# Expert weights of a mixture-of-experts trunk copied to bf16 in DRAM before their stage, and the slot-table scatters placed ahead of two weight loads

**Trace summary.** One profiled execution on the slowest core, in us unless ns is written; L12 is line 12 of the kernel. 1 busy time (PEld: TensorE's weight loads), 2 busy tenths in 40 slices (PEclk: granted clock), 3 DMA queues, 4 the chain that ended last, 5 costly groups with the idle time before them and its releaser, 6 DMA issues.

```text
span 2844.2 us, 42681 instructions; the slowest of 8 cores (2789.5 to 2844.2 us)
## 1 busy us (share of the span) xinstructions
PE 1963.9 (69%) x12518; PEld 1161.9 (41%) x12696; DVE 1212.1 (43%) x2518; ACT 1136.1 (40%) x2042; POOL 800.2 (28%) x999
## 2 busy tenths in 40 slices
PE   1368878787877677687786138983287887878860
PEld 0134444344333233233333017762265555555640
DVE  0255656566577267357455005665011111111127
ACT  1266666666544444343442116541122222222223
POOL 3043333332212321321122000024244444344410
PEclk9688989898998899898898569896698998999985
DMA  8975656524322521522432750007498988988959
GB/s 180 186 145 129 139 123 133 131 90 167 126 90 86 144 105 61 144 107 75 119 106 59 156 141 16 16 16 125 73 174 149 170 163 151 177 171 166 173 153 315
DMA packets 130032, 366.23 MB, mean 129 GB/s; under 512 B 34441, under 2 KB 57353, under 8 KB 107792
## 3 DMA queue, kind: packets, MB, share of 16 engines
q0 software_dynamic: 75552, 165.85, 34.0%
q1 hardware_dynamic: 45040, 164.09, 18.4%
q10 hardware_dynamic: 9216, 33.56, 3.5%
HBM read 567.83 MB, written 98.07 MB: 234 GB/s over the span
## 4 chain that ended last, share of the span: by engine, by line
PE 37%; DMA 24%; DVE 16%; issue 12%; ACT 4%; another core or an unknown queue 3%; POOL 2%; DVEq 1%; SPq 0%; ACTq 0%; POOLq 0%
DMA obuf<-s_ob,s_slots 10%; PE bank L510 9%; PE bank L490 6%; DVE s_cacc L1471 6%; PE bank L860 6%; PE bank L873 4%; DMA s_xTs<-xT_seq 3%; DMA x1s<-s_x1o 3%; PE bank L773 2%; PE bank L723 2%; DMA tab<-s_rec,s_desti 2%; POOL s_xTb L1991 2%; DVE s_Cm L1489 1%; DMA s_Wkv<-w_xkv 1%
## 5 line engine op out<-in xcount | busy, mean ns | idle before, releaser
L510 PE MATMUL bank<-s_wsb,s_xTb 128*128 128x512 bf16 x1492 | 360.5, 392 | 31.2 <-DMA s_wsb<-wst 15.9
L1471 DVE SCALAR_TENSOR_TENSOR s_cacc<-s_pre,s_convw,s_cacc 128x512 f32<-128x512 f32 x480 | 359.9, 750 | 35.1 <-DVE s_cacc L1471 0.9
L860 PE MATMUL bank<-s_xbT,s_wring 128*128 128x256 bf16 x3008 | 339.5, 274 | 2.3 <-ACT s_xbT L1284 1.5
L860 PEld LDWEIGHTS bank<-s_xbT,s_wring 128*128 128x128 bf16 x3008 | 295.7, 98 | 49.1 <-issue 4.1
L873 PE MATMUL bank<-s_wring,s_hgT 128*128 128x512 bf16 x705 | 205.0, 442 | 91.9 <-DVE s_hgT L1918 72.6
L1927 DVE COPY s_ob<-bank 128x512 f32<-128x512 f32 x94 | 65.0, 692 | 435.0 <-DMA obuf<-s_ob,s_slots 251.3
L1991 POOL TENSOR_SCALAR s_xTb<-s_xTs,s_gmix 128x512 bf16<-128x512 f32 x128 | 199.8, 1562 | 131.5 <-DMA s_xTs<-xT_seq 130.9
L510 PEld LDWEIGHTS bank<-s_wsb,s_xTb 128*128 128x128 bf16 x1536 | 147.6, 100 | 202.2 <-issue 52.7
L1461 DVE TENSOR_TENSOR s_pre<-bank,s_rbc 128x512 f32<-128x512 f32 x160 | 110.2, 689 | 269.1 <-PE bank L490 225.1
L510 PE MATMUL bank<-s_Wv,s_xTb 128*128 128x512 bf16 x747 | 188.2, 393 | 36.6 <-ACT s_vw L980 35.2
L958 ACT ACTIVATE s_cacc<-s_pre,s_convb,s_convw 128x512 f32<-128x512 f32 x160 | 129.7, 810 | 195.3 <-DVE s_pre L1461 195.1
(11 more groups left out here) (277 smaller groups left out, 3277.0 us busy)
## 6 DMA issues: line engine op xcount, KB each, us to landing
s_wsb<-wst SPq DMA_DIRECT2D x74, 1024.0 KB, 5.0
s_xt<-xseq ACTq DMA_DIRECT2D x64, 512.0 KB, 4.4
s_xTs<-xT_seq SPq DMA_DIRECT2D x128, 256.0 KB, 3.7
s_wring<-w1r POOLq DMA_DIRECT2D x32, 1024.0 KB
s_wring<-w3r POOLq DMA_DIRECT2D x32, 1024.0 KB
s_wring<-w2r POOLq DMA_DIRECT2D x32, 1024.0 KB
wst<-w_in POOLq DMA_DIRECT2D x16, 1024.0 KB, 12.4
s_wring<-obuf SPq DMA_DIRECT2D x16, 1024.0 KB, 13.7
```

Of the source, the lines that this page charges most:

```text
L510: ins = pe.matmul(bk[:], lhsT=xin(s)[:, kc, c * 128:(c + 1) * 128], rhs=w[:, kc, off:off + 512], start=kc == 0, stop=kc == 7)
L860: ins = pe.matmul(banks[2 * q + m][:, i * CAP:(i + 1) * CAP], lhsT=w[:, kc, fc * 128:(fc + 1) * 128], rhs=xbT[n % 2][:, kc, :], start=kc = ...
L1471: dve.scalar_tensor_tensor(out=cacc[n % 4][:], in0=pre[n % 4][:, j:j + 512], scalar=convw[:, ci, j:j + 1], in1=cacc[n % 4][:], op0=ALU.mul ...
```

**Old kernel.**

| | before |
|---|---|
| time, median of 3 runs | 2840.37 us (2831.26 to 2867.37) |
| profiled execution, its own time | 2845.27 us |
| its span, slowest core (2) | 2844.2 us |
| spans of the 8 cores | 2789.5 to 2844.2 us |
| mean granted TensorE clock, die 0 / die 1 | 0.864 / 0.862 |
| PE busy | 1963.9 us (69%) |
| DVE busy | 1212.1 us (43%) |
| ACT busy | 1136.1 us (40%) |
| POOL busy | 800.2 us (28%) |
| software queue q0 | 165.85 MB, 34.0% of 16 engines |
| HBM read / written | 567.83 / 98.07 MB |

**Task.**

```python
def reference(x, mem, ...):                       # x: (2, 8192, 1024) float32
    x = x + hybrid_mixer(rmsnorm(x, norm_mix_g), ...)          # mLSTM + spatial gating
    x = x + memory_cross_attention(rmsnorm(x, norm_x_g), ...)  # 256 memory tokens
    x = x + hierarchical_moe(rmsnorm(x, norm_moe_g), ...)      # 32 experts, 2 per token
    return rmsnorm(x, norm_f_g)

def block_ffn(args):                              # one padded block of tokens of one expert
    tok, e = args
    xb = xt[tok]                                  # rows of 1024
    hb = jax.nn.silu(xb @ w1[e]) * (xb @ w3[e])   # w1, w3: 1024 x 512
    return hb @ w2[e]                             # w2: 512 x 1024
```

**Modification.** A DRAM tensor `web` holds w1, w3 and w2 of experts 4 to 31 in bf16. Each is filled by three casting DRAM-to-DRAM transfers an expert on GpSimd's queue: four experts in each of the last four mixer steps, four after the attention's weight loads, and one with each of the first eight chunks of the routing. A load of one of these experts is then a single bf16 transfer of 3 MB. The loads of blocks 1 and 2 are issued after the last table scatters and no longer before them.

```diff
--- before.py
+++ after.py
@@ -26,6 +26,9 @@
 FAR = 65536
 EPS = 1e-6
 NSB = 3
+FIRST = 4
+CONV_MIX = 4
+CONV_ATT = 12
 GROUPS = {"k0": 1024, "k1": 1536, "q0": 0, "q1": 512, "v0": 2048, "v1": 2560, "o0": 3072, "o1": 3584, "u0": 4104,
           "u1": 4616, "sv0": 5128, "sv1": 5640, "ga0": 6152, "ga1": 6664, "gb0": 7176, "gb1": 7688, "out0": 0, "out1": 512}
 GNUM = {g: n for n, g in enumerate(GROUPS)}
@@ -79,6 +82,7 @@
     wst = nc.dram_tensor("wst", [18, 128, 8, 512], BF16, kind="Internal").ap()
     xn3d = nc.dram_tensor("xn3d", [NCH * 128, D], BF16, kind="Internal").ap()
     obuf = nc.dram_tensor("obuf", [2 * NCH * 128, D], F32, kind="Internal").ap()
+    web = nc.dram_tensor("web", [NE * 128, 3 * 4096], BF16, kind="Internal").ap()
     tab = nc.dram_tensor("tab", [128 * NE * 16, 2], I32, kind="Internal").ap()
     tab_rows = tab.rearrange("(p n) r -> p (n r)", p=128)
     tab_pairs = tab.rearrange("(n t) r -> n (t r)", t=2)
@@ -289,6 +293,11 @@
             seq = ([((e + 0.5) / NE, e) for e in range(NE)]
                    + [(0.14 + 0.85 * (j + 0.5) / NOV, NE + j) for j in range(NOV)])
             seq = [blk for place, blk in sorted(seq)]
+            n_conv = CONV_MIX * (NS - PS) + CONV_ATT
+            converted = [e for e in range(FIRST, NE) if (e - FIRST) * n_conv // (NE - FIRST) != (e - FIRST + 1) * n_conv // (NE - FIRST)]
+
+            def landed(n):
+                return sum(16 if seq[m] in converted else 48 for m in range(n % 4, n + 1, 4))
 
 
         phase_done, h_mul, xTb_rdy, ein_v, PT_rdy, gif_ps, dg_rdy = (
@@ -848,7 +857,7 @@
 
             def up(n):
                 pe.wait_ge(xbT_rdy, 2 * n + 2)
-                pe.wait_ge(gath_in[n % 4], 48 * (n // 4 + 1))
+                pe.wait_ge(gath_in[n % 4], landed(n))
                 for q in range(2):
                     if n:
                         pe.wait_ge(hg_rdy, 2 * (n - 1) + q + 1)
@@ -2020,6 +2029,12 @@
                 pool.dma_start(out=x1s[r0:r0 + 128, g * 512:(g + 1) * 512], in_=x1o[u % 2][:],
                                accum_op=ALU.add).then_inc(x1_st[u % 2], 16)
 
+            def convert(k):
+                e = converted[k]
+                for m in range(3):
+                    pool.dma_start(out=web[e * 128:(e + 1) * 128, m * 4096:(m + 1) * 4096],
+                                   in_=we_d[m][e * 128:(e + 1) * 128, :]).then_inc(wst_in, 16)
+
             pool.dma_start(out=Wif[:], in_=w_in_v[:, :, 4096:4104]).then_inc(wkv_in, 16)
             pool.dma_start(out=Wk[:], in_=w_in_v[:, :, 1024:2048]).then_inc(wkv_in, 16)
             pool.dma_start(out=Wv[:], in_=w_in_v[:, :, 2048:3072]).then_inc(wkv_in, 16)
@@ -2040,6 +2055,7 @@
                         g = list(GROUPS)[2 * s + i // 4]
                         src = w_out_v if g[:3] == "out" else w_in_v
                         pool.dma_start(out=wst[GNUM[g]], in_=src[:, :, GROUPS[g]:GROUPS[g] + 512]).then_inc(wst_in, 16)
+            pool.wait_ge(wst_in, 16 * 18)
             for s in range(PS, NS):
                 for i in range(16):
                     n = 8 * PS + 16 * (s - PS) + i
@@ -2047,6 +2063,8 @@
                     halo_in(n + 4)
                     if s > PS and 7 <= i < 15:
                         store(s - 1, i - 7)
+                for k in range(CONV_MIX):
+                    convert(CONV_MIX * (s - PS) + k)
                 for kc in range(8):
                     if s > PS:
                         scale_x(s + 1, kc)
@@ -2068,6 +2086,11 @@
                 if g:
                     pool.wait_ge(kv_mm, 2 * g)
                 pool.dma_start(out=Wkv[:], in_=w_xkv_v[:, :, g * 512:(g + 1) * 512]).then_inc(kvw_in, 16)
+            done = CONV_MIX * (NS - PS)
+            up_front = CONV_ATT - 8
+            for k in range(up_front):
+                convert(done + k)
+
             def scatter_slots(g):
                 pool.wait_ge(picked_v, 9 + g + 1)
                 for c in range(4 * g, 4 * g + 4):
@@ -2084,6 +2107,11 @@
             def load_weights(n):
                 if n >= 4:
                     pool.wait_ge(dn_ps, 4 * (n - 3))
+                if seq[n] in converted:
+                    pool.wait_ge(wst_in, 16 * 18 + 48 * n_conv)
+                    pool.dma_start(out=wring[n % 4][:].rearrange("p m f -> p (m f)"),
+                                   in_=web[seq[n] * 128:(seq[n] + 1) * 128, :]).then_inc(gath_in[n % 4], 16)
+                    return
                 for m in range(3):
                     if seq[n] < NE:
                         pool.dma_start(out=wtile(n, m),
@@ -2138,18 +2166,20 @@
                 if n >= 4:
                     pool.wait_ge(xn3_st[n % 4], 16 * (n // 4))
                 pool.tensor_copy(out=xn3B[n % 4][:], in_=xn3f[n % 2][:]).then_inc(xn3B_rdy, 1)
+                if n < 8:
+                    convert(done + up_front + n)
                 if n == 9:
                     scatter_slots(0)
                 if n == 13:
                     scatter_slots(1)
                     pool.wait_ge(sc_ps, 4 * NP)
                     load_weights(0)
-                    pool.wait_ge(pv_ps, 4 * NP)
-                    load_weights(1)
+            scatter_slots(2)
+            scatter_slots(3)
+            pool.wait_ge(pv_ps, 4 * NP)
+            load_weights(1)
             pool.wait_ge(xo_ps, 4 * NP)
             load_weights(2)
-            scatter_slots(2)
-            scatter_slots(3)
             pool.wait_ge(lg_v, NP)
             pool.wait_ge(tab_io, 32)
             for i in range(4):
```

**Estimate beforehand.** The expert stage (718 us, DMA engines 0.89 busy) was to become TensorE-bound at 578 us. 2840 - 110 (expert stage) - 5 (handoff) + 25 (conversions in the mixer) = 2750 us, range 2700 to 2808.

**After the run.** Slower: a run takes 11.6% more time than it did.

The kernel became slower: 3165.11 us (median of 4 runs, 3150.57 to 3175.33) against 2836.76 us before (median of 4 runs), a ratio of 1.116 with a 95% interval of 1.110 to 1.122. The forecast was 2750 us.

The account below looks back on a forecast made before the run.

Parts of the forecast that it names:

- 5 to 10 us a mixer step, 25 us in all: Mixer: sixteen conversions delay x loads with two buffers and lengthen issue, costing 5 to 10 us a step, 25 us in all.
- about 137 us: Mixer: the length the prediction took for each step, of which conversions would use 80 us of DMA.
- stand it: Mixer: streamed weights, having three buffers, would withstand the conversions' DMA traffic; only x loads and issue were charged.
- The second failed step: Attention: twelve conversions of about 20 us DMA each fit where the slices show almost no traffic, at no cost.
- sized at 20 us from the casting loads: Mixer and attention: each of 28 conversions takes about 20 us of DMA.
- four were put at 80 us a step: Mixer: sixteen conversions take 80 us of DMA in each step, on top of a share of 0.36.
- 110 us gained: Expert stage: lighter weight loads leave TensorE as the bound, up to 140 us less, taken as 110 us.
- about 0.6 was forecast: Expert stage: the queue drops to about 60% of the stage, from DMA engines 0.89 busy.
- put at 9 to 12 us: Expert stage: one expert's 3 MB of plain bf16 lands in 9 to 12 us.
- 5 us gained: After attention: table scatters land at once instead of after 46 us; 0 to 10 us gained, taken as 5.
- The gathers' part of the reading: After attention: the row gathers then queue behind the same two weight loads, limiting the gain to 0 to 10 us.
- The way to the other side: Mixer: draining transfers hold GpSimd 40 us or more in four steps, attention's weight loads wait; about 2900 us; slower: 0.06.

**Why the prediction was wrong.**

The forecast was 2750 us, faster; the kernel took 3165 us, slower by 12%. **The main cause is the traffic of the 28 DRAM-to-DRAM conversions** (one conversion is one expert: three casting transfers). With 27 of them left out and everything else of the change kept, the kernel took 0.991 of the time before; with them it takes 1.116. They cost about 355 us in two places: some 222 us in the last four mixer steps and some 130 us between the mixer's end and the first expert block.

**The step that failed most: 5 to 10 us a mixer step, 25 us in all.** It measured 222 us. The steps, between the first gain products of one and the next, took 224, 222 and 212 us before, and 152 us from the last to the mixer's end; after, 320, 314, 222 and 178 us. (The prediction's "about 137 us" for a step was a misreading as well.) The prediction asked whether the engines have room on average; the kernel waits for the loads in the burst. Twelve transfers, four conversions, are issued within some 6 us, then the engines are full for over 100 us, and the x loads, streamed weights and products that the step needs next are stuck: an x load lands in 19 to 27 us instead of 3.8, and TensorE works 42 of 133 us and 30 of 120 us. With 16 KB float32 rows (8 KB written) beside rows of 2 KB, the two queues moved about as many packets each, 641 and 587, so the queue with small packets got little. Cutting the conversions' rows from 16 KB to 2 KB let the mixer end 135 us earlier, on average of the cores, at the same bytes; about 100 us of the loss stayed, and what they are is open. The three-buffer ring of streamed weights, which I trusted to "stand it", was empty when it counted: SyncE issues x loads and weight loads in one order, so slow x loads also delayed the issue of the weights, which then took 43 us to arrive. The Trainium skill, in "DMA: Bandwidth & Descriptors", section "Queues, rings and completion order", says that each engine goes round robin between its queues at packet granularity; with whole rows this trace agrees (641 and 587 packets, 519 and 519), with cut rows it shows 4.4 small packets for one.

**The second failed step: twelve conversions "fit" into the quiet part of attention.** A conversion was sized at 20 us from the casting loads. It writes its result to DRAM too: in attention the software queue wrote 27.26 MB in 262 us, 104 GB/s, with the engines at a share of 1.00, so the 3.15 MB of one take 30 us and twelve take 363 us and not 240. The same size was wrong in the mixer, where four were put at 80 us a step and kept the engines full for 120 to 133. A conversion reads twice what it writes, so with the 15 GB/s of the other queues this is 3 x 104 + 15 = 327 GB/s of DRAM traffic. The Trainium skill, in "HBM Reference", section "Specifications (TRN2)", gives about 358 GB/s as a core's effective share; the trace's 327 lies below it, and no run here tells a limit of the memory from one of the engines. The backlog was still there when the last scatters were issued: the wait for them grew from 46 to 164 us. Conversions in attention alone gave a stretch of 581 us behind the mixer's end, conversions in the mixer alone 452 us, and before it was 464 us. The kernel's last quiet time is followed at once by transfers that everything waits for, and a queue that works through its backlog first turns the overrun into waiting.

The kernel before could have shown both. It casts its streamed weights from DRAM to DRAM too, 1 MB at a time, in rows of 1 KB written; the first row is of its page, the second of its DMA view in 150:560, where these copies run:

```profile
wst<-w_in POOLq DMA_DIRECT2D x16, 1024.0 KB, 12.4
...
s_xTs<-xT_seq SPq DMA_DIRECT2D x68, 256.0 KB, 3.7
```

A megabyte took 12.4 us to land beside other traffic, so three megabytes could be put at up to 37 us, as an estimate. And x loads beside such single copies of small rows kept their median of 3.7 us (10.2 at most): what is new in the change is the burst of twelve and the long rows.

**The expert stage: 110 us gained was forecast, 51 us measured; the mechanism was right, the size was hidden by something else.** The weights' reads halved (the DMA share fell to 0.52 where about 0.6 was forecast) and the store waits left the chain. A light load, put at 9 to 12 us, landed in a median of 13.0 us where only one conversion was kept. On the die without the stalls the stage went from 713 to 567 us (core 4), 12.1 us a block, which is even more than the forecast. On the other die it took 660 to 674 us, because the three weight gathers of each overflow block, which here carry next to nothing, come with a stall of VectorE and ScalarE: both sit idle for 5 to 9 us. Before, both dies took about as long, 696 to 711 us with such stalls and 686 to 713 without; that the store waits hid them there is argued from this and not tried. The slowest core sets the time. Without the gathers all cores take 566 to 582 us and the kernel, free of 27 conversions, 0.959 of the time before in place of 0.991.

**The handoff: 5 us gained was forecast, nothing measured.** With the new order alone the stretch from the mixer's end to the first block takes 464.0 us, as before: the wait for the scatters fell from 46 to 11 us and did not vanish, the reading of the finished table, on another queue beside the same two weight loads, took 15.8 us for 1.9, and the first row gather behind these loads 25.9 us for 2.1. The gathers' part of the reading was right, the table's was missing.

**The way to the other side was named, with the wrong engine.** The prediction gave 2900 us if GpSimd were held for 40 us or more in each of four steps while the transfers drain and attention's first weight loads waited too. GpSimd was not held (nine issues in 4.5 us); the loads of another queue were, by 96 and 92 us in the first two steps and by 10 and 26 us in the others, and the first of attention's weight loads landed as fast as before (21.9 us for 23.1). The chance of 0.06 for slower was far too small: the sum rested on a byte count of idle slices.

**What to carry to other kernels.**

Background traffic is priced by what it does to the landing time of the loads that the path waits for during the burst, not by the mean share of the DMA engines. Look at its row size against that of the loads beside it, and try it spread, one small transfer at a time, as the kernel before does with its streamed weights; for the conversions no run tried that. A copy to a cheaper format costs its read, its write and the second read; here 30 us of the queue's time, to save some 9 us of engine time an expert (a share of 0.87 in 716 us before and 0.52 in 708 us after, over 28 experts). Each core paid this for itself: the bytes written to DRAM by one core rose from 98 to 186 MB for the same 28 experts on all eight. Whether one shared copy would pay was not tried. Before work is put ahead of a stage in an ordered queue, add up whether it is drained when the stage's first transfer is issued.

**What the runs showed of the hardware that was not expected.**

- Two queues that were both busy moved packets one for one when the packets were large: 519 and 519, with 7.2 KB and 5.0 KB written each.
- A DRAM-to-DRAM cast from float32 to bf16 ran at 104 GB/s written (27.26 MB in 262 us) with all 16 engines busy and eight cores at work; 15 GB/s went over the other queues.
- Groups of indirect gathers that carried next to nothing, their indices being out of bounds, came with VectorE and ScalarE idle for 5 to 9 us, on the four cores of one die and not on the other: 668 and 566 us for the same stage. Which die it was went with the chip: die 1 in the four profiles from one chip (new order alone, sixteen conversions with long and with short rows, one conversion), die 0 in that from another (twelve conversions in attention) and in those of before and after. Here one stall after, core 0 (start us, us, instruction, idle before):

```profile
2427.06 0.99 POOL L2121 DMA_INDIRECT s_wring<-w2r,s_idxWi  x1 [0.30 <-issue]
2427.53 0.60 ACT L1302 ACTIVATE s_silu<-bank 128x512 f32<-128x512 f32 x1 [3.58 <-PE bank L869]
...
2432.66 0.69 DVE L1927 TENSOR_TENSOR s_hgT<-bank,s_silu 128x512 bf16<-128x512 f32 x1 [6.78 <-remote]
2433.35 1.93 ACT L1293 COPY s_xbT<-bank 128x1024 bf16<-128x1024 bf16 x2 [5.23 <-remote]
```

VectorE's input was ready when the activation ended at 2428.13 us, and it began at 2432.66 us.
